# The experts' down weights on GpSimd's DMA queue, the gate and up weights on SyncE's, with one semaphore for each load

## The edit

`item_loads` takes the issuing engine and the kinds of weights as arguments. SyncE issues the up and gate loads, GpSimd the down loads, each in its own order; both wait for the same slots as before (load j - 7). `e_landed` has 21 semaphores, one for each load of an item, where it had 7, one for each slot.

```diff
-        e_landed = [sem(f"e_landed{i}") for i in range(E_SLOTS)]
+        e_landed = [sem(f"e_landed{i}") for i in range(len(E_LOADS))]
...
+        def given_back(q, j, i):
+
+            kind, ch = E_LOADS[j]
+            q.wait_ge({"gate": gate_done, "up": up_done, "down": down_done}[kind], i * CHUNKS + (ch + 1))
+
+        def item_loads(q, kinds, e, i):
+
+            first = True
+            for j, (kind, ch) in enumerate(E_LOADS):
+                if kind not in kinds:
+                    continue
+                if kind == "down":
+                    src = w_e_down[0, bass.ds(e, 1), 512 * ch:512 * ch + 512, :]
+                else:
+                    w = w_e_gate if kind == "gate" else w_e_up
+                    src = w[0, bass.ds(e, 1), :, 512 * ch:512 * ch + 512]
+                if j >= E_SLOTS:
+                    given_back(q, j - E_SLOTS, i)
+                elif not isinstance(i, int):
+                    given_back(q, j - E_SLOTS + len(E_LOADS), i - 1)
+                elif j < RAW:
+                    s = len(SLOTS) - RAW + j
+                    q.wait_ge(lo_piece, 2 * (FIRST_HALF[s] + SLOTS[s][3]))
+                elif first:
+                    q.wait_ge(piece_used, 2 * HALVES)
+                    first = False
+                q.dma_start(e_load(kind, ch)[1], src.rearrange("a (p k) n -> p (a k) n", p=P))\
+                    .then_inc(e_landed[j], 16)
...
-            item_loads(0, 0)
+            item_loads(sp, ("up", "gate"), 0, 0)
...
-                item_loads(e, i)
+                item_loads(sp, ("up", "gate"), e, i)
...
             pool.dma_start(rconsts, shape_consts[:, K_KEPT:K_COLS]).then_inc(router_in, 16)
+            item_loads(pool, ("down",), 0, 0)
+            pool.wait_ge(tab_done, 1)
+            n_items = pool.value_load(itab[0:1, 0:1], min_val=NEXP, max_val=ITEMS)
+            with pool.Fori(1, n_items) as i:
+                e = pool.value_load(itab[0:1, bass.ds(i + 1, 1)], min_val=0, max_val=NEXP - 1)
+                item_loads(pool, ("down",), e, i)
...
-                pe.wait_ge(e_landed[j % E_SLOTS], i * (16 * len(E_LOADS) // E_SLOTS) + 16 * (j // E_SLOTS + 1))
+                pe.wait_ge(e_landed[j], i * 16 + 16)
```

## The computation

```
D_MODEL = 1024; N_EXPERTS = 8; TOP_K = 2; D_FF_E = 3584

def swiglu(h, w_g, w_u, w_d):
    return (jax.nn.silu(h @ w_g) * (h @ w_u)) @ w_d

def moe_swiglu(h, w_router, w_g, w_u, w_d):
    shp = h.shape
    t = h.reshape(-1, D_MODEL)
    logits = (t @ w_router).astype(jnp.float32)
    top_v, top_i = lax.top_k(logits, TOP_K)
    top_w = jax.nn.softmax(top_v, axis=-1)
    gate = jnp.sum(jax.nn.one_hot(top_i, N_EXPERTS, dtype=jnp.float32) * top_w[..., None], axis=1).astype(h.dtype)
    out = jnp.zeros_like(t)
    for e in range(N_EXPERTS):
        out = out + gate[:, e:e + 1] * swiglu(t, w_g[e], w_u[e], w_d[e])
    return out.reshape(shp)
```

## The kernel as it stood

| | before |
|---|---|
| median of 3 runs | 1833.43 us |
| profiled execution, its own time | 1832.15 us |
| span of the profile | 1830.3 us |
| TensorE matmul busy | 1717.9 us (94%) |
| GpSimd busy | 92.7 us (5%) |
| VectorE busy | 632.0 us (35%) |
| ScalarE busy | 518.7 us (28%) |
| hardware queue (SyncE's) | 519.68 MB in 205952 packets |
| software queue (GpSimd's) | 4.01 MB in 2256 packets |

### Its profile

One profiled execution on the slowest core, in us unless ns is written; L12 is line 12 of the kernel. 1 busy time (PEld: TensorE's weight loads), 2 busy tenths in 40 slices (PEclk: granted clock), 3 DMA queues, 4 the chain that ended last, 5 costly groups with the idle time before them and its releaser, 6 DMA issues.

```text
span 1830.3 us, 31874 instructions
## 1 busy us (share of the span) xinstructions
PE 1717.9 (94%) x14271; PEld 1063.5 (58%) x14271; DVE 632.0 (35%) x1021; ACT 518.7 (28%) x823; POOL 92.7 (5%) x106
## 2 busy tenths in 40 slices
PE   4999998999999899988999999999999899988997
PEld 2899986999898789987333423333333333423333
DVE  2487675444445568685300101111101011110112
ACT  2445543333333355542100111112111111111111
POOL 3020041000000010040000000000000000000000
PEclk8999998999999999997999999999999999999998
DMA  9364686677773544437477899999999999999990
GB/s 348 119 237 145 209 297 211 230 258 279 258 263 132 185 169 150 154 138 280 155 305 295 312 402 399 399 399 386 390 391 392 400 400 401 397 399 398 398 381 25
DMA packets 208340, 525.68 MB, mean 287 GB/s; under 512 B 5172, under 2 KB 11522, under 8 KB 201040
## 3 DMA queue, kind: packets, MB, share of 16 engines
q1 hardware_dynamic: 205952, 519.68, 76.1%
q0 software_dynamic: 2256, 4.01, 0.9%
HBM read 521.93 MB, written 1.74 MB: 286 GB/s over the span
## 4 chain that ended last, share of the span: by engine, by line
PE 77%; DMA 10%; DVE 6%; issue 2%; ACT 2%; POOL 1%; SPq 1%; POOLq 0%; DVEq 0%; ACTq 0%
PE ps L1961 12%; PE ps L2007 10%; PE ps L1539 10%; PE ps L1540 9%; PE ps L1541 9%; DMA raw<-in_w_e_gate_dram 6%; PE ps L1967 5%; PE ps L1948 5%; PE ps L1955 4%; PE ps L1545 3%; PE ps L2023 2%; DVE wlo L947 2%; PE ps L1603 2%; PE ps L1920 1%; DMA e_raw<-in_w_e_gate_dram 1%
## 5 line engine op out<-in xcount | busy, mean ns | idle before, releaser
L1539 PE MATMUL ps<-acts_hi,whi 128*128 128x256 f32 x1600 | 463.7, 290 | 18.4 <-DVE wlo L947 5.6
L1540 PE MATMUL ps<-acts_lo,whi 128*128 128x256 f32 x1600 | 455.0, 284 | 0.0
L1541 PE MATMUL ps<-acts_hi,wlo 128*128 128x256 f32 x1600 | 454.8, 284 | 0.0
L1539 PEld LDWEIGHTS ps<-acts_hi,whi 128*128 128x128 f32 x1600 | 309.0, 193 | 38.1 <-issue 24.8
L947 DVE TENSOR_TENSOR wlo<-raw,whi 128x1024 fp32r<-128x1024 f32 (+1 forms) x220 | 265.0, 1247 | 190.1 <-ACT whi L623 189.8
L1540 PEld LDWEIGHTS ps<-acts_lo,whi 128*128 128x128 f32 x1600 | 309.3, 193 | 0.8 <-issue 0.7
L1541 PEld LDWEIGHTS ps<-acts_hi,wlo 128*128 128x128 f32 x1600 | 309.2, 193 | 0.0
L623 ACT ACTIVATE whi<-raw 128x1024 fp32r<-128x1024 f32 (+1 forms) x220 | 219.7, 1050 | 83.1 <-DMA raw<-in_w_ff_gate_dram 32.9
L1955 PE MATMUL ps<-raw,KTt 128*32 128x512 f32 x384 | 167.5, 592 | 1.7 <-DMA raw<-in_w_e_gate_dram 1.7
L1499 DVE TENSOR_TENSOR big<-ps,big 96x512 f32<-96x512 f32 x28 | 19.2, 687 | 392.7 <-ACT big L872 392.7
L1961 PE MATMUL ps<-e_raw,KTt 128*32 128x512 f32 x1056 | 154.0, 592 | 0.0
(11 more groups left out here) (307 smaller groups left out, 2032.7 us busy)
## 6 DMA issues: line engine op xcount, KB each, us to landing
e_raw<-in_w_e_down_dram SPq DMA_DIRECT2D x40, 2048.0 KB, 19.0
raw<-in_w_e_up_dram SPq DMA_DIRECT2D x32, 2048.0 KB, 19.1
e_raw<-in_w_e_gate_dram SPq DMA_DIRECT2D x32, 2048.0 KB, 17.3
raw<-in_w_ada_dram SPq DMA_DIRECT2D x24, 2048.0 KB, 8.2
raw<-in_w_e_gate_dram SPq DMA_DIRECT2D x24, 2048.0 KB, 17.1
e_raw<-in_w_e_up_dram SPq DMA_DIRECT2D x24, 2048.0 KB, 19.1
raw<-in_w_in_dram SPq DMA_DIRECT2D x22, 2048.0 KB, 8.9
raw<-in_w_e_down_dram SPq DMA_DIRECT2D x16, 2048.0 KB, 19.0
```

Source lines behind the costliest of these rows:

```text
L1539: mm(out, a_hi, b_hi, start=start, stop=False, skip_group_check=shared)
L1540: mm(out, a_hi, b_lo, start=False, stop=False, skip_group_check=shared)
L1541: return mm(out, a_lo, b_hi, start=False, stop=stop, skip_group_check=shared)
```

## A guess before measuring

The prediction took TensorE and DMA loading as close limits in the experts, with DMA engines full wherever TensorE waits. Its terms, 3 x 2 - 5, came to about nothing: 1834 us, between 1814 and 1858 us.

## On the chip

The kernel now needs 1.1% more time.

The changed kernel takes 1852.09 us (median of 4 runs, 1850.52 to 1852.97), the kernel before 1832.19 us beside it (4 runs). The ratio is 1.011, with a 95% interval of 1.0086 to 1.0133: about 20 us slower. The profiled execution has a span of 1851.3 us.

The account below looks back on a forecast made before the run.

Parts of the forecast that it names:

- likeliest case: Whole kernel: time within 0.5% of the kernel before, forecast 1834 us, chance 0.43.
- Wherever TensorE waits, the DMA engines are full: Experts: loads run at 399 GB/s with over three in flight, so deeper queues should not raise the rate.
- A gate load can land up to 5.3 us later: Three two-strip items: down loads share the engines with gate loads, costing a few us each, taken as 3 x 2.
- Down loads leave earlier in three-strip items: Three-strip items: the rate has 7 GB/s to gain, about 2% of some 250 us, 5 us.
- GpSimd's issue and its 6.3 us of landing hide: Experts: GpSimd has nothing else to do, and its small-load landing time of 6.3 us hides behind 19 us.
- The strongest way to slower: Two-strip items: down loads take more than their share, 3 x 8 = 24 us, 1857 us; slower had chance 0.30.
- the clock's part: Two-strip items: clock loss grows by half of the 5.3 us of added wait per item.

## Afterwards

### Why the prediction was right in its range and wrong in its likeliest case

**The main cause.** The change costs 20 us (1852.09 against 1832.19 us) because down loads on their own queue overtake gate loads that TensorE needs sooner. One gate load of the first two-strip item landed 23.9 us after its issue, where it took 14.1 us; two down loads, one of them issued 11 us after it, landed before it. With both queues at work the engines took one packet from each in turn, 93 and 93 in 4 us; the down load's hold 16 KB and the others' 2 KB, so it took 89% of the bytes. TensorE's waits for gate weights rose from 31.1 to 52.2 us, which is the whole difference of the spans. It is the order and not the software queue: with all loads on SyncE's one hardware queue, and only each down load issued before the gate load instead of behind it, the kernel took 1849.27 us against 1829.98, and its three two-strip items took 104.5 to 104.8 us, as in the changed kernel (104.6 to 104.9). With the down loads on ScalarE's hardware queue it took 1862.77 us. With the software queue kept but each down load held until the gate load had landed, the waits for gate weights were 2.8 us and the time 1840.55 us. The 21 semaphores alone cost nothing (1831.08 against 1831.49 us).

**"Wherever TensorE waits, the DMA engines are full", so that deeper queues give nothing: right.** In the stretch of the first two-strip item both kernels moved the same bytes, some 360 and 400 GB/s, and TensorE was still busy 9.8 us less in the changed one.

**"A gate load can land up to 5.3 us later, a few us for each of three two-strip items, 3 x 2 us": right in kind, mis-sized.** This is the term that failed. TensorE's waits in the three items (with the first chunk behind each) were 7.6, 8.8 and 14.8 us before and 17.3, 17.5 and 17.4 us after: 9.7, 8.7 and 2.6 us more, 21 us where the sum had 6. The 5.3 us are one down load in front of one gate load. The trace has two in front of it, 9.8 us more from issue to landing, and waits of up to 9.7 us came twice in each of these items. What let the second one past was the shared turn: it was issued 11 us after the gate load.

**"Down loads leave earlier in three-strip items, where the rate can still gain 5 us": wrong.** The rate was lower there, 366 and 378 GB/s instead of 392 and 389, with TensorE always busy. A TensorE that has fallen behind has full slots, and full slots leave the engines idle. Before, the third two-strip item, with only one three-strip item between it and the second, began with 7.4 MB of weights landed ahead of their use, where the first two had 10.3 and 9.6 MB, and it waited longest, 14.8 us; after, it was 10.3, 9.7 and 9.9 MB and the waits alike. The 2.5 MB more at the third item are worth some 6 us (2.5 MB / 399 GB/s), an estimate; they are why that item got only 2.6 us worse.

**"GpSimd's issue and its 6.3 us of landing hide": right.** Its issues took 0.53 us each, the down loads landed after 10.5 us, and TensorE never waited for down weights in the changed kernel.

**The strongest way to slower, 1857 us: the mechanism that came.** It had the down loads take more than their share, at 5.3 us an item and half as much again for the clock. The waits were larger than that, 21 us in all, and the clock's part did not come: PE's busy time over the span was 1717.9 us before and 1718.0 us after, for the same 14271 matmuls. So its sum came near with two errors of opposite sign, 16 us of waits that were 21 and 8 us of clock that were nothing. The stated range held the measured time because this rival set its upper end; the likeliest case, within 0.5%, did not come, and slower had been given 0.30.

**What stays open.** With gate loads on GpSimd's queue the profiled execution took 1840.79 us, but four others 1849 to 1853 us, which no trace here explains. That the size of the packets sets the size of the loss was not shown, nor how much of it comes from the down loads' somewhat sooner start: with down packets of 3.9 KB instead of 16 KB, two thirds of the bytes instead of 89%, the waits for gate weights were 56.8 us and not fewer, but the engines also moved 386 GB/s instead of 401, and packets of 2 KB on both queues were never run. How the 19.3 us of the kernel with the swapped order divide between bandwidth and the later issue of its gate loads is open too.

### What to carry to other kernels

When the DMA engines are full, one queue in the order of use can be worth more than two, here by 20 us: a queue is also a list of priorities. A second one beside it takes turns packet by packet, so that a load issued there lands ahead of loads that wait in the longer queue, whether it is urgent or not; with the longer contiguous runs it also gets most of the bytes. Before splitting loads over queues, ask which load the waiting engine waits for, and what will now travel beside it. A rate that falls while the compute engine is busy is a sign of full buffers. Before calling it a loss, compare the lead with which the next stretch begins: here it was no smaller.

### What the runs showed of the hardware that was not expected

- The software queue joined two runs of 2 KB into one packet: gate loads on GpSimd's queue and the halved down loads came in packets of about 4 KB, while SyncE's queue sent the same gate loads in packets of 2 KB. Runs of 16 KB stayed whole: a down load was 144 packets on GpSimd's queue (8064 more for 56 loads), on SyncE's (8064 fewer) and on ScalarE's (7056 for 49).
- Full engines moved 386 or 387 GB/s with packets of 2 KB alone and 386 with packets of 2 and 4 KB, but 433 with packets of 16 KB among them.
- Idle time can be dearer in small pieces. The changed kernel and the one with the swapped order ran the same 14271 matmuls, but with busy times of 1718.0 and 1725.9 us: the first had 6 waits for gate weights of up to 9.7 us, the second 12 of up to 4.7 us. In the second, after a wait of 4.21 us the first three pairs of matmuls on one line took 1.07 to 1.09 us each, and from the fifth on 0.61 us, the clock going from its lower level (1.2 GHz) back to 2.4 GHz; after a wait of 9.37 us in the changed kernel it was four pairs, hardly more for twice the wait. So the mean granted clock is a poor measure of the cost: at 1400 to 1500 us it was 0.91 in the changed kernel and 0.95 in the other. The number of waits does not settle it alone either: the kernel before had 12, some of them under 1 us, and was busy 1717.9 us. The Trainium skill, page "TensorE: Matmul & The Clock Gate", section "Part 1: The HAM clock gate", describes a gate that sets the clock by how busy TensorE has been recently; the slower pairs after these waits agree.
